# Weight units over all tokens in four column pieces in place of three, in a hybrid SSD and attention decoder step

### What is the reference?

```python
def trunk_layer(x, conv_prev, ssm_h0, attend, w_in, conv_w, conv_b, ...):
    proj = x @ w_in
    z, xbc, dt, q, k, v, gates = jnp.split(proj, IN_SPLITS, axis=-1)
    xbc, conv_state = causal_dwconv(xbc, conv_prev, conv_w, conv_b)   # 4 taps, then silu
    xs, bm, cm = jnp.split(xbc, [D_INNER, D_INNER + SSM_GROUPS * D_STATE], axis=-1)
    ...
    y, h_last = ssd_scan(xs_h, dt, a, bm, cm, ssm_h0)                 # chunks of 128 tokens
    y = gated_rms_norm(y + xs_h * d_skip, z, ssm_norm_w)
    ssm_out = y @ w_ssm_br
    attn_out = attend(q, k, v, sb_logit_bias) @ w_attn_br             # stick-breaking attention
    mixed = jax.nn.sigmoid(g_ssm) * ssm_out + jax.nn.sigmoid(g_attn) * attn_out
    x = layer_norm(DEEPNORM_ALPHA * x + mixed @ w_out, ln1_g, ln1_b)
    hid = jnp.square(jax.nn.relu(x @ w_up))
    x = layer_norm(DEEPNORM_ALPHA * x + hid @ w_down, ln2_g, ln2_b)
    return x, k, v, h_last, conv_state
```

### What was edited?

The pieces carry their PSUM bank and the offset within it. All units but the first take four pieces of 256, 256, 256 and 258 columns: the first two lie in one bank, the third and the fourth in a bank each. The calls between steps are spread over the 32 steps in place of 24, and the copies out of PSUM follow the new places.

```diff
 NPIECE = NT // 3
-PIECES = [(n * NPIECE, (n + 1) * NPIECE) for n in range(3)]
+PIECES = [(n, 0, n * NPIECE, (n + 1) * NPIECE) for n in range(3)]
+QUARTERS = [(0, 0, 0, 256), (0, 256, 256, 512), (1, 0, 512, 768), (2, 0, 768, NT)]
+STEPS = 3 * KT
...
                 if k_outer:
-                    order = [(k, n) for k in range(KT) for n in range(3)]
+                    order = [(k, p) for k in range(KT) for p in PIECES]
                 else:
-                    order = [(k, n) for n in range(3) for k in range(KT)]
-                for i, (k, n) in enumerate(order):
-                    lo, hi = PIECES[n]
+                    order = [(k, p) for p in QUARTERS for k in range(KT)]
+                for i, (k, (bank, at, lo, hi)) in enumerate(order):
                     if k_outer:
                         pe.wait_ge(s_xl, k + 1)
-                    op = passes(PS[:, b0 + n, 0:NPIECE], i_split % SETS, k, xh[:, k, lo:hi], xl[:, k, lo:hi], k == 0,
-                                k == KT - 1)
+                    op = passes(PS[:, b0 + bank, at:at + hi - lo], i_split % SETS, k, xh[:, k, lo:hi], xl[:, k, lo:hi],
+                                k == 0, k == KT - 1)
                     if i == len(order) - 1:
                         op.then_inc(s_unit, 1)
-                    for f in between:
-                        f(i)
+                    for step in range(STEPS * i // len(order), STEPS * (i + 1) // len(order)):
+                        for f in between:
+                            f(step)
...
-                nc.scalar.copy(raw[:, 3:3 + 2 * NPIECE].rearrange("p (a b) -> p a b", a=2), PS[:, b0:b0 + 2, 0:NPIECE])
-                nc.scalar.copy(raw[:, 3 + 2 * NPIECE:3 + SEQ], PS[:, b0 + 2, 0:SEQ - 2 * NPIECE])
+                nc.scalar.copy(raw[:, 3:3 + 768], PS[:, b0:b0 + 2, :].rearrange("p a b -> p (a b)")[:, 0:768])
+                nc.scalar.copy(raw[:, 3 + 768:3 + SEQ], PS[:, b0 + 2, 0:256])
                 nc.scalar.copy(raw[:, 3 + SEQ:6 + SEQ], convp[:, ct, 5:8])
-                nc.scalar.copy(raw[:, RAWLEN - 1:RAWLEN], PS[:, b0 + 2, SEQ - 2 * NPIECE:SEQ + 1 - 2 * NPIECE]).then_inc(s_raw, 1)
+                nc.scalar.copy(raw[:, RAWLEN - 1:RAWLEN], PS[:, b0 + 2, 256:257]).then_inc(s_raw, 1)
...
-                nc.scalar.copy(dst.rearrange("p (a b) -> p a b", a=3), PS[:, b0:b0 + 3, 0:NPIECE]).then_inc(s_kv, 1)
+                nc.scalar.copy(dst[:, 0:768], PS[:, b0:b0 + 2, :].rearrange("p a b -> p (a b)")[:, 0:768])
+                nc.scalar.copy(dst[:, 768:NT], PS[:, b0 + 2, 0:NT - 768]).then_inc(s_kv, 1)
```

### Where does the old version spend its time?

One profiled execution on the slowest core, in us unless ns is written; L12 is line 12 of the kernel. 1 busy time (PEld: TensorE's weight loads), 2 busy tenths in 40 slices (PEclk: granted clock), 3 DMA queues, 4 the chain that ended last, 5 costly groups with the idle time before them and its releaser, 6 DMA issues.

```text
span 752.6 us, 12707 instructions; the slowest of 8 cores (732.6 to 752.6 us)
## 1 busy us (share of the span) xinstructions
PE 713.9 (95%) x5278; PEld 671.3 (89%) x5278; DVE 381.7 (51%) x534; ACT 292.4 (39%) x486; POOL 250.2 (33%) x329
## 2 busy tenths in 40 slices
PE   4839999999999999999999999999999999999995
PEld 4729995997989999999999999999899998999995
DVE  4307852603488898777888887776502012000003
ACT  4106421502566555666665555655410002110002
POOL 0440001820346644544566544554510111221000
PEclk9969999999999999999999999999999999999998
DMA  8920071323322222111222222112998885888820
GB/s 256 246 95 29 29 236 52 99 64 88 106 67 74 74 74 74 65 36 49 74 74 74 74 76 74 46 34 78 319 351 289 298 302 174 293 292 295 298 94 29
DMA packets 36808, 102.57 MB, mean 136 GB/s; under 512 B 4720, under 2 KB 13328, under 8 KB 36752
## 3 DMA queue, kind: packets, MB, share of 16 engines
q1 hardware_dynamic: 27728, 92.30, 37.5%
q0 software_dynamic: 2112, 5.27, 2.2%
q10 hardware_dynamic: 6912, 4.20, 2.1%
HBM read 98.76 MB, written 2.99 MB: 135 GB/s over the span
## 4 chain that ended last, share of the span: by engine, by line
PE 88%; DVE 4%; DMA 3%; issue 3%; SPq 1%; ACT 1%; DVEq 0%; ACTq 0%
PE PS L632 26%; PE PS L358 13%; PE PS L359 12%; PE PS L360 12%; PE PS L390 5%; PE PS L396 4%; PE PS L533 4%; PE PS L564 4%; DMA cst_sb<-cst 2%; PE PS L548 1%; PE PS L462 1%; PE PS L487 1%; PE PS L549 1%; PE PS L550 1%; DMA ring<-w 1%
## 5 line engine op out<-in xcount | busy, mean ns | idle before, releaser
L358 PE MATMUL PS<-xh,wh 128*128 128x342 f32 x600 | 203.9, 340 | 18.6 <-DVE xl L982 10.8
L359 PE MATMUL PS<-xl,wh 128*128 128x342 f32 x600 | 194.6, 324 | 4.2 <-issue 4.2
L360 PE MATMUL PS<-xh,wl 128*128 128x342 f32 x600 | 194.0, 323 | 3.9 <-issue 3.9
L358 PEld LDWEIGHTS PS<-xh,wh 128*128 128x128 f32 x600 | 115.1, 192 | 34.3 <-issue 30.0
L360 PEld LDWEIGHTS PS<-xh,wl 128*128 128x128 f32 x600 | 115.2, 192 | 5.6 <-issue 5.5
L359 PEld LDWEIGHTS PS<-xl,wh 128*128 128x128 f32 x600 | 115.3, 192 | 4.8 <-issue 4.8
L699 ACT ACTIVATE work<-work 128x1024 f32<-128x1024 f32 (+5 forms) x67 | 64.6, 973 | 135.2 <-DVE work L1279 109.6
L1001 DVE SCALAR_TENSOR_TENSOR xs<-raw,convp_sb,xs 128x1028 f32<-128x1028 f32 x60 | 83.1, 1385 | 2.1
L1396 POOL TENSOR_TENSOR work<-work 128x1024 f32<-128x1024 f32 x16 | 38.0, 2374 | 123.2 <-DVE work L1174 123.2
L1298 DVE SCALAR_TENSOR_TENSOR work<-work,PS 128x129 f32<-128x129 f32 x8 | 2.3, 290 | 111.1 <-PE PS L632 111.1
L390 PE MATMUL PS<-xo,ring 128*128 128x129 f32 (+1 forms) x448 | 53.7, 275 | 0.0
(11 more groups left out here) (195 smaller groups left out, 1173.8 us busy)
## 6 DMA issues: line engine op xcount, KB each, us to landing
ring<-w SPq DMA_DIRECT2D x92, 512.0 KB, 5.0
late<-w SPq DMA_DIRECT2D x72, 512.0 KB, 5.4
work<-x SPq DMA_DIRECT2D x4, 513.0 KB, 8.2
big<-x SPq DMA_DIRECT2D x4, 513.0 KB, 12.5
big<-cum_scr ACTq DMA_DIRECT2D x16, 128.0 KB, 3.1
kT_v<-h ACTq DMA_DIRECT2D x16, 64.0 KB, 2.7
hl<-hlast POOLq DMA_DIRECT2D x16, 64.0 KB, 4.3
hd<-kT_v ACTq DMA_DIRECT2D x16, 64.0 KB, 3.0
```

The costliest lines, as they stand in the source:

```text
L358: mm(out, w_hi, hi, start=start, stop=False)
L359: mm(out, w_hi, lo, start=False, stop=False)
L360: return mm(out, w_lo, hi, start=False, stop=stop)
```

### How long did it take before?

| | before |
|---|---|
| time, median of 3 runs | 764.08 us (762.42 to 768.54) |
| span of the profiled execution, slowest core | 752.6 us |
| spans of the 8 cores | 732.6 to 752.6 us |
| mean granted TensorE clock of the 8 cores | 0.983 to 0.997 of 2.4 GHz |
| TensorE matmul busy | 713.9 us (95%), 5278 instructions |
| TensorE weight load busy | 671.3 us (89%), 5278 instructions |
| VectorE, ScalarE, GpSimd busy | 381.7, 292.4, 250.2 us |

### Faster or slower?

New time over old: 1.0124, so slower.

The changed kernel took 773.11 us (median of 12 runs) beside 763.74 us for the kernel before in the same comparison: 1.0124 of the time before, 95% interval 1.0101 to 1.0148. It is slower by 1.2%. Repeated on a chip where the kernel before takes 749.41 us, it took 757.37 us, 1.0082 (1.0043 to 1.0121). In some runs the cores of one die have a lower granted clock and the run is longer; such runs count in the medians, and the ratios leave them out.

What follows compares the result with a forecast made beforehand. TensorE was taken to bound the kernel where the change acts. 576 more matmuls at 9.8 ns add 5.6 us, giving 769.7, with copies at nothing; leaning a little below, the forecast was 769 us, range 759 to 776.

Steps and rivals of the forecast that it cites:

- 576 more matmuls: All units but the first: one matmul more per set, 9.8 ns each beyond its columns, 5.6 us in all.
- The straight line through 342 and 512 columns: All-token matmuls: 158.6 and 232.5 ns give 0.435 ns per column and 9.8 ns per matmul; 256 columns take about 121 ns.
- The matmuls over all tokens run back to back: All-token matmuls on TensorE: the waits ahead of them add up to little against 592 us of overlapping busy time.
- What a set of three or four matmuls costs lands on the end almost one for one: All-token matmuls: TensorE bounds the kernel there, so a set's cost reaches the end time almost one for one.
- The copies out of PSUM cost nothing: Key and value copies, cut 768 + 256 for 684 + 340: no cost, as ScalarE waits 70.8 us for TensorE.
- The other way out: All-token sets: 256 columns at 112 ns, a set 447 for 476 ns, 17 us back, 747 us; faster by over 1%: 0.12.

### Why the prediction came out as it did

The direction and roughly the size were right: 769 us was forecast from 764, with 759 to 776 as the range, and 773.11 was measured. The sum behind it was made of the wrong term, so that the number came close is in good part luck: it held 5.6 us for 576 more matmuls that run back to back, which cost 1 to 2, and nothing for the stops, where the rest was lost.

**The main cause.** The change loses where TensorE is kept short of matmuls, on the one die of the chip whose cores end late in every kernel with the gathers (the late die). While GpSimd gathers the pages of the decode caches, matmuls on that die come 0.7 to 2.9 us apart whatever their width. Four pieces need more of them for the same columns, came into the first stop 1.8 us sooner on the core looked at most closely, and come into a second one in the second key unit: 0.7 to 2.5 us of waits on all twelve cores of late dies with four pieces there, at most 0.2 us with three. The clock falls to 1.2 GHz for some us in or behind the long stops. On one chip, four pieces took 757.37 us, and three pieces of 512, 256 and 258 columns with the same places in PSUM 749.32. On that core of the late die, 5.9 of its 7.3 us lay ahead of the last copy of the V units. Four pieces in the 8 units ahead of the main loop alone brought 1.0057 (1.0017 to 1.0096) of the time before, in the 16 slots of the loop alone 0.9986 (0.9952 to 1.0020). With the gathers left out, both stops were gone, the two dies ran alike and four pieces stood about 1.7 us over three (three and two runs).

**576 more matmuls (24 units, 8 row blocks, 3 passes) at 9.8 ns, 5.6 us: mis-sized.** This is the term that failed. The trace shows under 3 ns for one: fifteen slots of the main loop went from 320.2 us with three pieces to 320.9 with four, for 360 more matmuls, which is 2 ns each, and from 320.0 to 321.0 between the profiles before and after. The rest of the loss, some 6 of 8 us, was a term that the sum had at nothing: the stops. The straight line through 342 and 512 columns was the right tool, but its 158.6 ns for 342 columns came from seven matmuls with times rounded to 10 ns, and a price of a few nanoseconds is the difference of such numbers: four others of the same trace, from 299.85 to 300.48 us, give 157.5, and with that alone the price falls from 9.8 to 6.6 ns. The measured 118 ns for 256 columns, against 121 forecast, brings four pieces within 2 ns of three (4 x 118.3 = 473 against 3 x 157.5 = 472.5). The Trainium skill, "TensorE: Matmul & The Clock Gate", Part 1, section "Wait — 56ns, not 53.3ns?", states a fixed 2.5 ns or so per matmul that shows only at 2.4 GHz; the slots, with 2 to 3 ns, agree with it. The trace doesn't agree with its pace of columns over 2.4 GHz: by that and the 2.5 ns 342 columns would take 145 ns, and the trace has 157.

**"The matmuls over all tokens run back to back": wrong in one place.** The profile before had it: a granted clock of 0.6 in the third of its 40 slices, and 12.9 us of issue waits ahead of the three lines of all-token matmuls (4.8, 4.2 and 3.9), the first of them here:

```profile
PEclk9969999999999999999999999999999999999998
...
L358 PE MATMUL PS<-xh,wh 128*128 128x342 f32 x600 | 203.9, 340 | 18.6 <-DVE xl L982 10.8 <-issue 4.8 <-DMA cst_sb<-cst 2.7
```

They were read as small beside 592 us of busy time. An average over 25 units hid that one of them all but stands still (12.4 us of issue waits between 38.8 and 54.5 us), and that there the price is per matmul and not per column.

**What a set of three or four matmuls costs lands on the end almost one for one: right where nothing stops.** On the die without stops the change cost 2.3 us by the median of its cores, with 0.8 to 0.9 of them in the fifteen slots.

**The copies out of PSUM cost nothing: right.** The first copy of each result took 798 ns in place of 729, and with three pieces (512, 256 and 258 columns) in the new places and with the new copies the kernel took 0.9988 (0.9957 to 1.0018) of the time before.

**The other way out, 256 columns at the 112 ns of the query units' float32 matmuls and 17 us gained: didn't happen.** They took 118.

**Not settled: the lower clock in the first comparison.** There the profile after shows a granted clock of 0.81 to 1.00, by stretches of 10 us, for 150 us behind the slots; when the changed kernel ran again it had 1.00. That stage took 221.6 us against 207.3, 14 us more. Both kernels stood about that much higher in the first comparison (763.74 against 749.41, and 773.11 against 757.37), so it is likely that the kernel before had the lower clock there too and that it belongs to the chip or the occasion and not to the change, but no trace of the kernel before from those runs shows it. For the same reason the 1.2% of that comparison can't be split by stages as the 8 us of the second can. Its profile after does show both stops on all four cores of one die, with 6.7 to 10.5 and 0.9 to 2.5 us of issue waits.

### What carries over to other kernels?

Price a split of matmuls where they run back to back and, apart from it, where TensorE waits for issue: here 576 extra matmuls cost 1 to 2 us by their price in the first place, and some 6 us came from the second. Before a page of before and a time of before are put into one sum, compare the profiled span with the timed runs; here they did not belong together. And ask which die a whole-chip time comes from: a change that costs one die 8 us and the other 2 is a change at a place that only one die stands at, not in the loop.

### What did the runs show of the hardware?

- While GpSimd's gathers ran, from some 10 us after the first one, matmuls on one die of the chip came 0.7 to 2.9 us apart for about 12 us, close to multiples of 0.73 us, with the DMA engines 23 to 54% busy; on the other die, with the same gathers at the same time, they came every 118 to 120 ns. Which die it is differs from chip to chip. Without the gathers no core of either die stood. The DMA queue that carries instructions moved nothing in those 12 us (its 16 KB transfers of about 1 us lay at 32 and 57 us), so what holds the matmuls back, and whether plain loads would do it too, stays open: only leaving the gathers out was tried.
- A matmul of float32r took 118, 157 and 232 ns for 256, 342 and 512 columns at the full granted clock, which is 0.44 ns per further column. At the granted half it took 285 ns for 342 columns (12 matmuls in 3.42 us behind the stop of the kernel before), which is one column per cycle of 1.2 GHz; the full clock thus gave back less than half of that time.
- The same program had a granted clock of 0.81 to 1.00 in its float32 stage behind the slots, changing within tens of us, in one comparison, and 1.00 throughout in another.
